# Layer 0's shift and scale computed in blocks of 128 channels, with three first tiles taken through chunk by chunk

### What is the reference?

```python
for l in range(DEPTH):                                   # DEPTH = 2, D_MODEL = 1024
    mod = jax.nn.silu(c) @ ada_w[l] + ada_b[l]           # ada_w[l]: 1024 x 3072
    shift, scale, gate = jnp.split(mod[:, None, :], 3, axis=-1)
    mod_c = jax.nn.silu(c_ctx) @ ada_w[l] + ada_b[l]     # the same for the context rows
    shift_c, scale_c, gate_c = jnp.split(mod_c, 3, axis=-1)
    h = rmsnorm(x, norm_pre[l]) * (1.0 + scale) + shift
    hc = rmsnorm(xc, norm_pre[l]) * (1.0 + scale_c) + shift_c
    ...                                                  # h @ w_in, mixer, output projection
    x = x + gate * rmsnorm(y, norm_post[l])
```

### What was edited?

Shift and scale of layer 0 are both computed on TensorE, a block of 128 output channels at a time: 2 parts x 8 chunks of 128 x 128 weights, stationary, against the two columns of `cond_silu`. The result is already in columns. A block of modulation weights is 1 MiB, and each weight chunk is loaded behind the block after its own. The first matmuls of a chunk need only its own block. Three tiles (0, 1 and 2) instead of two are taken through chunk by chunk, tile 2 one chunk behind the others; its sums lie in the banks that the transposes used. The rows of the three tiles are kept in SBUF (`ramp_x`) in place of PSUM. The scan steps 0, 1 and 2 are put into tile 3, and the fourth tile's rows are loaded and normed while the three are under way.

```diff
-RAMP = 2
+RAMP = 3
+XT_FROM = 2
...
-        ada = sb("ada", [P, ADA_SLOTS, D], at=setup_bufs)
-        adaT = sb("adaT", [P, ADA_SLOTS, D], at=setup_bufs)
...
+        ada = sb("ada", [P, ADA_SLOTS, 2, KC, P], at=setup_bufs)
+        ramp_x = sb("ramp_x", [P, RAMP, KC, P], at=setup_bufs)
...
+        mod_ps = [tp_ps[1][:, b, 0:4 * KC].rearrange("p (k a s) -> p k a s", a=2, s=2) for b in range(2)]
+        ramp_y = [y_ps[1], y_ps[0], tp_ps[0]]
...
+        RAMP_STEPS = [(t, c - t // 2) for c in range(KC + 1) for t in range(RAMP) if 0 <= c - t // 2 < KC]
...
         def sp_setup(e):
...
+            sp_load(e, 0, 0, 0, 0, True)
...
+            for k in range(KC + 1):
+                if k < KC:
+                    slot = k % ADA_SLOTS
+                    if k >= ADA_SLOTS:
+                        e.wait_ge(s_pe_set, k - ADA_SLOTS + 1)
+                    e.dma_start(ada[:, slot], A["ada_blocks"][k]).then_inc(s_sh_in[slot], 16)
+                if k:
+                    c = k - 1
+                    if c == KC - 1:
+                        e.wait_ge(*weights_done(0, 0))
+                    e.dma_start(w_first[c], weight_chunk(0, c)).then_inc(first_landed(c)[0], 16)
+                if k == 0:
+                    sp_load(e, 0, 1, 0, 1, True)
                 if k == 1:
+                    sp_load(e, 0, 2, 1, 0, False)
+                    sp_load_xT(e, 2)
+                if k == 5:
+                    sp_load(e, 0, 3, 1, 1, False)
+                    sp_load_xT(e, 3)
...
+        def pe_mod(e, k):
+
+            if k >= 2:
+                e.wait_ge(s_set, 6 + 2 * (k - 1))
+                e.wait_ge(s_xr, 1)
+            e.wait_ge(s_sh_in[k % ADA_SLOTS], 16 * (k // ADA_SLOTS + 1))
+            for part in range(2):
+                for c in range(KC):
+                    mm = e.matmul(mod_ps[k % 2][:, k, part, :], ada[:, k % ADA_SLOTS, part, c, :], cond_silu[:, c, :],
+                                  start=(c == 0), stop=(c == KC - 1))
+            mm.then_inc(s_pe_set, 1)
+
         def pe_setup(e):
...
+            pe_mod(e, 0)
+            e.wait_ge(s_const, 16 * N_FIRST)
+            pe_ramp_xT(e, 0)
+            pe_mod(e, 1)
+            pe_ramp_xT(e, 1)
+            for c in range(KC + 1):
+                for t, k in RAMP_STEPS:
+                    if k + t // 2 == c:
+                        pe_ramp_mm(e, t, k)
+                if c == 0:
+                    e.wait_ge(s_set, 8)
+                    pe_xT(e, 0, 2)
+                if c + 2 < KC:
+                    pe_mod(e, c + 2)
+                if c == 6:
+                    e.wait_ge(s_set, 20)
+                    pe_xT(e, 0, 3)
...
         def dve_setup(e, step):
...
-            for k in range(KC):
-                e.wait_ge(s_sc_in[k % ADA_SLOTS], 16 * (k // ADA_SLOTS + 1))
-                for st in range(2):
...
-                    e.scalar_tensor_tensor(out=mod_prod[:, :], in0=adaT[:, k % ADA_SLOTS, :], scalar=1.0,
-                                           in1=cond_row[:, st, :], op0=ALU.mult, op1=ALU.mult,
-                                           accum_out=ada_cols[:, 0, 1, k, st:st + 1]).then_inc(s_sc_used, 1)
...
+                if c < KC:
+                    e.wait_ge(s_pe_set, c + 1)
+                    b = [bias[:, a, c:c + 1].to_broadcast([P, 2]) for a in range(2)]
+                    step(e.tensor_tensor(scale[:, 0, c, :], mod_ps[c % 2][:, c, 1, :], b[1], ALU.add))
+                    e.tensor_tensor(shift[:, 0, c, :], mod_ps[c % 2][:, c, 0, :], b[0], ALU.add)
+                    step(e.scalar_tensor_tensor(out=scale[:, 0, c, :], in0=scale[:, 0, c, :], scalar=1.0,
+                                                in1=npre[:, 0, c:c + 1].to_broadcast([P, 2]), op0=ALU.add, op1=ALU.mult))
+                if c < KC and c % 2 == 0:
                     first_lo(e, c)
+                steps = [(t, k) for t, k in RAMP_STEPS if k + t // 2 == c]
+                for t, k in steps:
...
+                    e.tensor_scalar(ramp_raw[:, t, k, :], ramp_x[:, t, k, :], scale[:, 0, k, st:st + 1],
+                                    shift[:, 0, k, st:st + 1], ALU.mult, ALU.add).then_inc(s_r_raw, 1)
...
+        def scan_places(L):
+
+            return (1, 3, 7) if L == RAMP else (6,)
+
         def scan_steps(L):
 
-            return {1: [], 2: [0, 1]}.get(L, [L - 1] if L else [])
+            return {3: [0, 1, 2]}.get(L, [L - 1] if L > 3 else [])
...
+        def y_of(p, L):
+
+            return ramp_y[L] if p == 0 and L < RAMP else y_ps[L % 2]
```

More of the change, by code:

```diff
@@ L309, in build @@
         gate_flat = gate_post.rearrange("p g n -> p (g n)")
+        lam_in = gate_flat[:, 3 * HB:3 * HB + 4 * DH].rearrange("p (a d) -> p a d", d=DH)
+        lam_prod = gate_flat[:, 3 * HB + 4 * DH:3 * HB + 5 * DH]
         q_dec = gate_flat[:, 0:2 * HB].rearrange("p (d h n) -> p d h n", d=2, n=P)
@@ L391, in build @@
         tp_ps = [ps[:, 4 + 2 * j:6 + 2 * j, :] for j in range(2)]
-        rstd_rows = tp_ps[0][:, 0, 0:P]
+        rstd_rows = tp_ps[1][:, 0, P:2 * P]
         s_const = sem("s_const")
@@ L398, in build @@
         s_pe_set = sem("s_pe_set")
-        s_sc_in = [sem(f"s_sc_in{j}") for j in range(ADA_SLOTS)]
-        s_sc_used = sem("s_sc_used")
+        s_kv_in = [sem(f"s_kv_in{j}") for j in range(2)]
+        s_r_x = sem("s_r_x")
         s_r_raw = sem("s_r_raw")
@@ L604, in build, with ramp_step @@
                    w_raw[:, 0, :]]
[L605 to L612, removed]
+        mod_ps = [tp_ps[1][:, b, 0:4 * KC].rearrange("p (k a s) -> p k a s", a=2, s=2) for b in range(2)]
+        ramp_y = [y_ps[1], y_ps[0], tp_ps[0]]
+        ramp_hi = [a_hi[1], a_hi[0], ramp_split[:, 0]]
+        ramp_lo = [a_lo[1], a_lo[0], ramp_split[:, 1]]
+        RAMP_STEPS = [(t, c - t // 2) for c in range(KC + 1) for t in range(RAMP) if 0 <= c - t // 2 < KC]
+        def ramp_step(t, c):
+            return RAMP_STEPS.index((t, c)) + 1
         def first_landed(c):
@@ L638, in sp_setup @@
[L638 to L642, removed]
+            sp_load(e, 0, 0, 0, 0, True)
+            e.dma_start(ident[:, :], A["ident"]).then_inc(s_const, 16)
+            e.dma_start(npre[:, :, :], A["npre"]).then_inc(s_const, 16)
+            e.dma_start(adab[:, :, :], A["adab_cols"]).then_inc(s_const, 16)
@@ L643, in sp_setup @@
                     sp_load(e, 0, 2, 1, 0, False)
-                    for L in range(RAMP, RAMP + 2):
-                        sp_load_xT(e, L)
+                    sp_load_xT(e, 2)
+                if k == 5:
+                    sp_load(e, 0, 3, 1, 1, False)
+                    sp_load_xT(e, 3)
             e.dma_start(own_rows[:, :], A["own_rows"]).then_inc(s_more, 16)
-            e.dma_start(lam_in[:, :, :], row_broadcast(A["diff_lambda"][0])).then_inc(s_more, 16)
+            e.dma_start(lam_in, row_broadcast(A["diff_lambda"][0])).then_inc(s_more, 16)
@@ L665, in act_setup @@
             ins.then_inc(s_sete, 1)
-            for t in range(RAMP):
+            for t in range(2):
                 act_square(e, 0, 0, t)
                 act_norm(e, 0, t, t)
+                e.wait_ge(s_xT, t + 1)
+                e.activation(ramp_x[:, t], ramp_xT(t), ACT.Copy).then_inc(s_r_x, 1)
             act_first_hi(e, 0)
[L670 to L675, removed]
-                    act_norm(e, 0, 2, 0)
[L677 to L681, removed]
+            for c in range(KC + 1):
+                if c == 0:
+                    act_square(e, 0, 1, 0)
+                    act_norm(e, 0, 2, 0)
+                if c + 1 < KC:
+                    act_first_hi(e, c + 1)
+                for t, k in RAMP_STEPS:
+                    if k + t // 2 == c:
+                        e.wait_ge(s_r_raw, ramp_step(t, k))
+                        e.activation(ramp_hi[t][:, k, :], ramp_raw[:, t, k, :], ACT.Copy).then_inc(s_r_hi, 1)
+                if c == 6:
+                    act_square(e, 0, 1, 1)
+                    act_norm(e, 0, 3, 1)
         def act_first_hi(e, c):
@@ L690, in act_lam @@
             if L == LAM_TILES[1]:
-                e.wait_ge(s_set, 13)
+                e.wait_ge(s_set, 26)
                 e.activation(lam_exp[:, :], lam_sum[:, :], ACT.Exp).then_inc(s_sete, 1)
@@ L697, in pe_ramp_xT, with ramp_xT @@
             for c in range(KC):
-                last = e.transpose(ramp_xT(t, c), x_n[:, c * P:(c + 1) * P], ident[:, :])
+                last = e.transpose(ramp_xT(t)[:, c, :], x_n[:, c * P:(c + 1) * P], ident[:, :])
             last.then_inc(s_xT, 1)
-        def ramp_xT(t, c):
-            return tp_ps[t].rearrange("p b (k n) -> p (b k) n", n=P)[:, c, :]
+        def ramp_xT(t):
+            return ramp_y[t].rearrange("p b (k n) -> p (b k) n", n=P)
         def pe_ramp_mm(e, t, c):
-            e.wait_ge(s_r_lo, RAMP * c + t + 1)
+            e.wait_ge(s_r_lo, ramp_step(t, c))
@@ L708, in pe_ramp_mm @@
             e.wait_ge(*weights_done(0, c))
-            for a, w in ((a_hi[t], whi[0]), (a_hi[t], wlo[0]), (a_lo[t], whi[0])):
```

(134 more changed lines are left out.)

35 lines of the change are left out of this document (5 added, 30 removed).

### What does the profiler show before the change?

How to read it: one execution, slowest core, us unless ns; L and a number is a source line. 1 busy time by engine, 2 the same in 40 slices (tenths; PEclk the granted TensorE clock), 3 DMA queues, 4 the chain that set the end, 5 groups by cost and what they waited for, 6 DMA issues and landing times.

```text
span 1683.7 us, 21976 instructions; the slowest of 8 cores (1671.0 to 1683.7 us)
## 1 busy us (share of the span) xinstructions
PE 1627.3 (97%) x8358; PEld 1366.2 (81%) x8358; DVE 900.8 (54%) x1455; ACT 532.0 (32%) x935; POOL 590.9 (35%) x550
## 2 busy tenths in 40 slices
PE   6999999999999999999999999999999998899997
PEld 1788888888888888888888888888888886688886
DVE  5766663787634544444221244444355545379972
ACT  2433232222112222222222233323122223278871
POOL 0333332332433333332344431111133332158863
PEclk9899999999999999999999999999999999889999
DMA  9777877788774545554744435545555545856631
GB/s 287 213 232 232 246 216 194 219 233 216 207 207 131 182 136 164 171 138 131 225 175 172 167 124 175 162 151 163 145 174 176 181 156 178 269 196 210 223 129 51
DMA packets 188942, 309.65 MB, mean 184 GB/s; under 512 B 14541, under 2 KB 115301, under 8 KB 188837
## 3 DMA queue, kind: packets, MB, share of 16 engines
q1 hardware_dynamic: 188262, 306.15, 59.0%
q0 software_dynamic: 576, 2.10, 0.4%
HBM read 210.27 MB, written 97.92 MB: 183 GB/s over the span
## 4 chain that ended last, share of the span: by engine, by line
PE 81%; DMA 6%; DVE 6%; ACT 3%; SPq 2%; issue 2%; POOL 1%; ACTq 0%; DVEq 0%; POOLq 0%
PE ps L1680 34%; PE ps L1940 17%; PE ps L2534 12%; PE ps L2787 2%; PE ps L2800 2%; DMA w_raw<-in_w 2%; PE ps L2788 2%; PE ps L2759 2%; PE ps L2501 1%; PE ps L2502 1%; PE ps L2477 1%; PE ps L2499 1%; PE ps L1649 1%; ACT prob L2868 1%; PE ps L2514 1%
## 5 line engine op out<-in xcount | busy, mean ns | idle before, releaser
L1680 PE MATMUL ps<-whi,a_all 128*128 128x512 f32 x1856 | 515.4, 394 | 5.1 <-DVE a_all L1526 3.6
L1680 PEld LDWEIGHTS ps<-whi,a_all 128*128 128x128 f32 x1856 | 345.6, 189 | 76.4 <-issue 7.6
L1940 PE MATMUL ps<-a_all,whi 128*128 128x512 f32 (+1 forms) x1280 | 317.8, 369 | 0.8 <-DVE y_out L2029 0.7
L1680 PE MATMUL ps<-wlo,a_all 128*128 128x512 f32 x928 | 287.6, 391 | 0.0
L1940 PEld LDWEIGHTS ps<-a_all,whi 128*128 128x128 f32 x1280 | 227.5, 189 | 40.9 <-DVE y_out L2029 1.2
L1680 PEld LDWEIGHTS ps<-wlo,a_all 128*128 128x128 f32 x928 | 175.1, 189 | 37.5
L1940 PE MATMUL ps<-a_all,wlo 128*128 128x512 f32 (+1 forms) x640 | 183.4, 368 | 0.0
L2534 PE MATMUL ps<-whi,a_all 128*128 128x512 f32 x576 | 181.9, 408 | 0.0
L1940 PEld LDWEIGHTS ps<-a_all,wlo 128*128 128x128 f32 x640 | 116.0, 189 | 20.0
L1413 ACT ACTIVATE a_all<-a_raw 128x1024 fp32r<-128x1024 f32 x57 | 60.2, 1056 | 220.2 <-DVE a_raw L1518 205.5
L1265 POOL TENSOR_TENSOR wlo<-w_raw,whi 128x1024 fp32r<-128x1024 f32 (+1 forms) x48 | 112.1, 2336 | 47.9 <-ACT whi L1279 46.9
(11 more groups left out here) (208 smaller groups left out, 2357.4 us busy)
## 6 DMA issues: line engine op xcount, KB each, us to landing
w_raw<-in_w SPq DMA_DIRECT2D x60, 512.0 KB, 6.4
x_in_s<-in_x_all SPq DMA_DIRECT2D x36, 512.0 KB, 5.5
k_st<-kT SPq DMA_DIRECT2D x16, 1152.0 KB, 11.3
hT<-a_raw SPq DMA_DIRECT2D x34, 512.0 KB, 3.4
a_raw<-hT SPq DMA_DIRECT2D x64, 256.0 KB, 4.8
gate_post<-in_ada_wT SPq DMA_DIRECT2D x32, 512.0 KB, 5.9
kv<-y_out SPq DMA_DIRECT2D x18, 512.0 KB, 7.7
a_raw<-hT SPq DMA_DIRECT2D x18, 512.0 KB, 6.6
```

The costliest lines, as they stand in the source:

```text
L1680: mm = e.matmul(y_ps[j][:, b, :], a[:, k, :], w[:, k, b * HB:(b + 1) * HB], start=(k == 0 and a is x_hi and w is hi), stop=(k == KC - 1 an ...
L1940: mm = e.matmul(y_ps[j][:, a, 0:nt * P].rearrange("p (t n) -> p t n", n=P), w[:, k, cols], a_all[:, 0:nt, x, k, :], start=(k == 0 and x == ...
```

### How fast was the old version?

| what | value |
|---|---|
| time, median of 3 runs | 1683.97 us (1683.32 to 1687.18) |
| the profiled execution's own time | 1685.46 us |
| its span, slowest core | 1683.7 us (cores 1671.0 to 1683.7) |
| TensorE busy | 1627.3 us (97%) |
| VectorE / ScalarE / GpSimd busy | 900.8 / 532.0 / 590.9 us |
| TensorE's share of the chain that ended last | 81% |
| DMA's share of that chain | 6% |
| mean granted clock of TensorE, core by core | 0.986 to 0.992 |

### Faster or slower?

Change in run time: +2.1%.

The changed kernel takes 1725.83 us (median of seven runs, 1718.81 to 1912.83), the kernel before 1686.85 us in the runs beside it (1683.32 to 1726.88). The ratio is 1.0208, with a 95% interval of 1.0187 to 1.0229: 35 us slower. The forecast was 1678 us. In some executions the cores of one die show a lower granted clock than the others and finish later (here three of the seven, 1862.48 to 1912.83 us), and the ratio leaves these out.

A forecast was written before the change was run, and what follows sets the result against it. TensorE bounds nearly throughout, transfers first in the opening 90 us. Three tiles near 75, with scan steps 78 against 87, gain 9 us; 3 taken back leaves about 6: 1678 us, range 1669 to 1687.

The forecast's parts named there:

- The end of the first pass decides, and what happens there reaches the end: Behind the first pass: nothing changes there, so about 6 us gained should reach the end.
- Fewer bytes ahead of the first weight chunk, so real products start 18 us earlier, near 24 us: Kernel start: 3.5 MiB instead of 9.5 come before chunk 0 has landed; at 348 GB/s matmuls start 18 us earlier.
- A block costs 2.7 us, by the 84 ns of eight small transposes: Ramp: six modulation blocks, 32 matmul records each at 84 ns, take 16 us; called the least sure term.
- 24 steps of six products at 228 ns are 33 us: Ramp: from near 24 us TensorE's real matmuls, 24 steps of six at 228 ns each, take 33 us.
- the way to the other side: Blocks: two-column matmuls count as little work, half-clock products follow, about 2 us more each; about 1690 us; slower 0.15.
- Tile 3's rows normed during the ramp remove a 2.65 us wait: Tile 2: the 2.65 us wait for tile 3's norm and the half clock behind it go, within the 9 us gained.
- 3 us taken back for the backlog of three tiles' output and for a low clock in part of the ramp: Tile 3's start: three tiles' output work falls on VectorE and ScalarE together, ramp clock partly low; 3 us off the gain.
- the three tiles end near 75 us: Ramp's end: start near 24 us, 33 of matmuls, 16 of blocks and 2 of transposes; scan steps bring it to 78.

The follow-up runs named there:

- wide products and tile 4 ready: Changed kernel with modulation products over 128 columns instead of 2, and tile 4's rows loaded and normed at the end of the setup; ratio 1.0187.
- all blocks cut and tile 4 ready: Changed kernel with 2 of 16 products made in all eight modulation blocks, tile 4's rows loaded and normed at the end of the setup; 1706.54 us.

### Why was the prediction wrong?

**The main cause.** The modulation's products, moved to TensorE in blocks of 128 x 128 weights against two columns, lie on TensorE's path and leave its clock at half for much of the ramp, the stretch in which the first three tiles are taken through together (a mean of 0.77 on core 5, from 44 to 111 us). With two of sixteen products left in six of the eight blocks, everything else in place, the second pass started 26 us earlier, of 38 us lost, and the lowest time fell to 1698.48 us from the changed kernel's 1718.81. The clock's share was shown apart: with the same products over 128 columns instead of two, which at full clock adds only 0.1 us a block, the second pass started 14 us earlier. A smaller cause is a stand of 8.9 us in tile 3 (TensorE idle until tile 4's rows are normed), with the half clock behind it. With nearly all block products gone and tile 4 ready in time, the second pass started at 267.2 us, as before the change (267.0).

Point by point:

- *The end of the first pass decides, and what happens there reaches the end.* Right for the whole change: 38 us are lost by the start of the second pass, and 35 at the end.
- *Fewer bytes ahead of the first weight chunk, so real products start 18 us earlier, near 24 us.* Wrong: they start at 38.0 us, 4.4 earlier, so this step alone missed by 14 us. The step counted bytes only. The bytes came in time: the first weight chunk was issued at 5.4 us and none of the first three took over 18.0 us to land. But TensorE took 7.0 and 6.8 us for the first two blocks, after which it stood 8.1 us for a chain on ScalarE and VectorE (copy of the rows, split of the first weights, scale, split of the rows, with the third tile's square and the next chunk's split in between on ScalarE). With the products cut in all eight blocks they start at 30.8 us, so about half of the miss is the blocks and the rest that chain.
- *A block costs 2.7 us, by the 84 ns of eight small transposes.* Wrong, a term mis-sized: six blocks of the ramp took 26.4 us instead of 16. The row chosen had two partitions in its stationary operand and transposed; here 32 loads of 128 x 128 f32 weights follow one another, two for each plain f32 product. They do not hide behind a matmul of two columns: from 46 to 48 us the loads alone fill the stretch, 11 in 2.00 us. A record takes 113 ns at full clock, 187 to 217 at half. The Trainium skill, in "TensorE: Matmul & The Clock Gate", section "LDWEIGHTS (loading the stationary operand)", puts a weight load at the number of columns over 1.2, in ns, whatever the rows; for 128 columns that makes an estimate of 107 ns. The trace comes near it at full clock only, with 113 ns a record. At half clock a record took nearly twice that, and the eight transposes took 84 ns each with 128 columns too but two rows, under the estimate; there the measurement decides.
- *24 steps of six products at 228 ns are 33 us.* Wrong by 12 us, as much of this time was at half clock: between the first product at 38.0 us and the end of the ramp at 111.2 lie 73.2 us, and without 26.4 for blocks and about 2 for waits and the factors' products, 45 are left for these 144. The forecast had named this as the way to the other side and gave it 2 us a block and a chance of 0.15 for any slower time; that is about the size measured, but it was only one of the losses.
- *Tile 3's rows normed during the ramp remove a 2.65 us wait.* Right for tile 3's rows, and the wait came back larger for tile 4's. Their load was issued at 115 us behind the store of tile 0's result and TensorE stood 8.9 us, then ran at half clock. With the load issued in the setup the stand was 3.7 us; that kernel's lowest time was 1.5 us lower.
- *3 us taken back for the backlog of three tiles' output and for a low clock in part of the ramp.* Too little: with block products and the norm's stand both gone, a lead of 7.4 us over the kernel before shrank to 0 within two tiles, behind a chain on VectorE.

In all, the forecast had the three tiles end near 75 us. On core 5 they ended at 111.2: 14 us by the late start, 12 by the products between the blocks and 10 by the blocks. Tile 3 started 26 us later than before on that core (22 by the medians of the cores), and tile 3 itself lost about 13 more, part of it two scan steps that the kernel before had done in tile 2.

What stays open: how the 35 us divide exactly between direct time and clock, what the stand for the scan step comes from, and whether three tiles in the ramp would pay with the modulation left as it was; that wasn't tried.

### What carries over to other kernels?

Work moved to an engine that waits is free only until that wait ends: price it from a row with the same stationary shape, not from the smallest matmul at hand, and for plain f32 operands count two weight loads a product, as here. Look for the clock behind such products too: here blocks of two columns cost 26.4 us by their own time and about 12 by the half clock of the products between them. Whether it is cheaper to let the long side move, as the kernel before did, was not tried. When a wait is taken out, look one tile further, for the load and the norm that now come last in their queues.

### What did the runs show of the hardware?

- A TensorE that was busy without a gap stayed at half clock. In the changed kernel two-column products and transposes filled 12.7 to 29.9 us, and eight transposes took 1.95 us at the end of it. With 128-column products they took 1.03 us from 18.1 us on.
- The granted clock of a trace can be wrong before its first change. The changed kernel's rows say 1.00 up to 42 us:

```profile
38.00:40.00 2.00, 2.00 (x5) 1.00 0.96 324
```

  But products there took 1.05 us for two records, as at 52 us with 0.50. The Trainium skill says in "TensorE: Matmul & The Clock Gate", section "Seeing it yourself", that these clock events can be unreliable and should be cross-checked. This case agrees; here durations of one form were the check.
- In several executions two or more cores ran at a third value for part of the first pass. With wide products and tile 4 ready, core 5 did so for about 160 us; in the same stretch of 10 us core 2, which wasn't touched, has 51 records:

```profile
150.00:160.00 10.00, 10.00 (x44) 0.81 0.58 191
```

- VectorE's scaling of eight 128 x 128 pieces from SBUF to SBUF took 2.14 us with GpSimd idle, 4.1 to 4.3 us beside it on every second tile of the changed kernel, and 5.0 to 5.1 us on all eight cores with all blocks cut and tile 4 ready. The kernel before read the same pieces from PSUM and took 2.64 us on every tile.
